# An earlier norm product, one affine per copy of v, and a projection between key transposes and scores

## The edit

In the product order of TensorE the norm's matmul moves from behind v's second block to behind the first group of that block (group 4 of 0 to 15), and the third projection from the end of each chunk moves ahead of the next chunk's scores, behind the key transposes. In ScalarE's order the root moves from behind copy 8 of v to behind copy 6, and the eight affines, two behind each of the copies 12 to 15 before, stand one behind each of the copies 9 to 15 and one behind the last. No instruction is added or taken away.

```diff
@@ TensorE, mixer @@
                     m.then_inc(full, 1)
+                    if nb == 1 and c == 0:
+                        norm_sum(late_norms("M", t)[0])
                 done_with(t, "in", 4 + nb, f)
-                if nb == 1:
-                    norm_sum(late_norms("M", t)[0])
                 if nb == 2:
                     k_tokens(0, None)
                     scores(0, None)
@@ TensorE, a chunk @@
                 if c < 3:
                     k_tokens(c + 1, "high")
+                project(*next(fill), bank="high")
+                if c < 3:
                     scores(c + 1, "high")
-                project(*next(fill), bank="high")
@@ ScalarE, copies of v @@
-                if i == 8:
+                if i == 6:
                     root(late)
-                if i >= 12:
-                    if late == (0, 2) and i == 12:
+                if i >= 9:
+                    if late == (0, 2) and i == 9:
                         e.wait_ge(s_mods, 5)
-                    affine(late, 2 * i - 24)
-                    affine(late, 2 * i - 23)
+                    affine(late, i - 9)
+            affine(late, 7)
```

## The program it belongs to

```python
h = modulate(rms_norm(x, norm_mix[l]), sh2, sc2)      # per channel: scale and shift
q, k, v, g, u, a_r, a_p = jnp.split(h @ w_in[l], split_pts, axis=-1)
qh, kh = rope(q), rope(k) * RET_DK ** -0.5            # 4 heads of 256
vh = v.reshape(B, S, 4, 512)
ret = head_group_norm(retention_chunkwise(qh, kh, vh), ret_gn_w[l])  # chunks of 128
y_r = (silu(g) * ret) @ w_ret_branch[l]
y_p = causal_multiscale_pool(u, pool_lin[l], pool_scale[l]) @ w_pool_branch[l]
merged = sigmoid(a_r) * y_r + sigmoid(a_p) * y_p
x = x + g2 * (merged @ w_out[l])
# retention of one chunk:
scores = (qi @ ki.T) * inner_decay
out = scores @ vi + (qi * q_decay) @ state
state = chunk_decay * state + (ki * k_decay).T @ vi
```

## Where the time went without the edit

| what | value |
|---|---|
| median of three runs | 3622.24 us |
| the profiled execution, time and span | 3615.6 us, 3614.2 us |
| TensorE matmul busy | 3493.2 us (97%) |
| VectorE busy | 1677.4 us (46%) |
| ScalarE busy | 1049.8 us (29%) |
| GpSimd busy | 645.4 us (18%) |
| granted TensorE clock, mean of each core | 0.996 to 0.997 |
| chain that ended last, TensorE's share | 89% |

### Profiler output for the unedited kernel

One profiled execution on the slowest core, in us unless ns is written; L12 is line 12 of the kernel. 1 busy time (PEld: TensorE's weight loads), 2 busy tenths in 40 slices (PEclk: granted clock), 3 DMA queues, 4 the chain that ended last, 5 costly groups with the idle time before them and its releaser, 6 DMA issues.

```text
span 3614.2 us, 49331 instructions; the slowest of 8 cores (3606.4 to 3614.2 us)
## 1 busy us (share of the span) xinstructions
PE 3493.2 (97%) x16805; PEld 1602.9 (44%) x16805; DVE 1677.4 (46%) x2490; ACT 1049.8 (29%) x1594; POOL 645.4 (18%) x537
## 2 busy tenths in 40 slices
PE   2999999999999999999999999999999999999998
PEld 0444444444444444444444444444444444444443
DVE  5332463563246564655456455555533333333332
ACT  2221221312134051423415052341502222322331
POOL 1111020110132212223222222322201001110110
PEclk9999999999999999999999999999999999999999
DMA  9998979984563737556463734645254554555543
GB/s 228 198 177 210 196 197 225 178 258 165 169 208 120 227 105 216 163 157 198 126 218 101 225 136 153 199 131 206 111 198 148 189 201 164 197 194 188 204 158 131
DMA packets 135631, 647.97 MB, mean 179 GB/s; under 512 B 12000, under 2 KB 22368, under 8 KB 84064
## 3 DMA queue, kind: packets, MB, share of 16 engines
q1 hardware_dynamic: 104624, 588.73, 49.5%
q0 software_dynamic: 30768, 56.10, 12.0%
HBM read 644.26 MB, written 112.20 MB: 209 GB/s over the span
## 4 chain that ended last, share of the span: by engine, by line
PE 89%; DMA 4%; issue 2%; ACT 2%; DVE 1%; POOL 1%; SPq 0%; DVEq 0%; ACTq 0%; POOLq 0%
PE ps L436 31%; PE ps L511 20%; PE ps L445 16%; PE ps L626 6%; PE ps L583 5%; DMA arena<-ada_w 3%; PE ps L639 3%; PE ps L650 3%; PE ps L550 1%; PE ps L561 1%; POOL arena L1357 1%; PE ps L545 1%; PE ps L570 1%; DMA arena<-x 1%; ACT arena L979 1%
## 5 line engine op out<-in xcount | busy, mean ns | idle before, releaser
L436 PE MATMUL ps<-arena 128*128 128x512 bf16 x5632 | 1229.3, 381 | 44.4 <-DMA arena<-s 36.7
L436 PEld LDWEIGHTS ps<-arena 128*128 128x128 bf16 x5632 | 552.6, 98 | 717.3 <-issue 59.2
L511 PE MATMUL ps<-arena 128*128 128x512 bf16 x3584 | 807.4, 379 | 9.9 <-DVE arena L1228 4.1
L445 PE MATMUL ps<-arena 128*128 128x512 bf16 x2816 | 612.0, 379 | 0.0
L1090 DVE TENSOR_TENSOR arena<-arena,ps 128x512 bf16<-128x512 f32 x352 | 240.4, 685 | 714.4 <-PE ps L436 646.9
L511 PEld LDWEIGHTS ps<-arena 128*128 128x128 bf16 x3584 | 346.7, 98 | 423.4 <-issue 19.4
L1357 POOL TENSOR_TENSOR arena<-arena 128x512 f32<-128x512 f32 x184 | 250.1, 1385 | 1374.1 <-DVE arena L1032 1155.1
L858 ACT ACTIVATE arena<-ps 128x512 f32<-128x512 f32 x352 | 210.0, 597 | 832.6 <-PE ps L436 801.2
L445 PEld LDWEIGHTS ps<-arena 128*128 128x128 bf16 x2816 | 275.4, 98 | 332.3
L823 ACT ACTIVATE arena<-arena 128x512 f32<-128x512 f32 (+1 forms) x256 | 156.5, 625 | 853.7 <-DMA arena<-x_between 514.2
L1096 DVE SCALAR_TENSOR_TENSOR arena<-ps,arena 128x512 f32<-128x512 f32 x128 | 95.2, 744 | 329.2 <-PE ps L445 329.2
(11 more groups left out here) (81 smaller groups left out, 2308.1 us busy)
## 6 DMA issues: line engine op xcount, KB each, us to landing
arena<-s_in SPq DMA_DIRECT2D x144, 1024.0 KB, 5.8
arena<-s SPq DMA_DIRECT2D x132, 1024.0 KB, 6.2
arena<-s SPq DMA_DIRECT2D x96, 704.0 KB, 4.4
arena<-ada_w SPq DMA_DIRECT2D x72, 512.0 KB, 13.4
x_between<-arena SPq DMA_DIRECT2D x32, 1024.0 KB, 10.5
arena<-x_between SPq DMA_DIRECT2D x32, 1024.0 KB, 10.4
arena<-s_r SPq DMA_DIRECT2D x32, 1024.0 KB, 7.7
s<-ffn_w POOLq DMA_DIRECT2D x22, 1024.0 KB, 21.2
```

The source lines that it names most:

```text
L436: i = e.matmul(psf(f), lhsT=w[:, dc, c0:c0 + 128], rhs=hT[t % 2][:, dc, :], start=dc == 0, stop=dc == 7)
L445: i = e.matmul(psf(f), lhsT=w[:, s, :], rhs=hidden(s), start=s == 0, stop=s == NS - 1)
L511: m = e.matmul(psf(f), lhsT=held[name][:, dc, i % 4 * 128:(i % 4 + 1) * 128], rhs=h[:, dc, :], start=dc == 0, stop=dc == 7)
```

## On the chip

About level: a run takes 0.33% less time than it did.

The kernel took 3612.8 us (median of nine executions), against 3623.62 us for the kernel before in the same comparison. Four of the nine of each kernel took 3656 us or more, after the change with one die at a lower granted clock, and are left out of the comparison; the other five have the medians 3610.27 and 3622.24 us. That is 12.0 us or 0.33% less: ratio 0.9967, 95% interval 0.9954 to 0.9981.

A forecast was written before the change was run, and what follows sets the result against it. TensorE sets the mixer's pace, so its standstills count: 7.4 us go, of 3.2 us some 0.7 stays, less about 0.8 us for norm products, that is 9 us, fill nothing; forecast 3613 us, range 3608.5 to 3619.5.

The forecast's parts named there:

- The heads' products (the first products of a chunk) waited for the last copy of v: TensorE's heads' products in the mixer: 7.4 us of waits for the copy of v on ScalarE would go.
- The sum of 9 us for the end of v: Mixer gain: 7.4 us go, all but some 0.7 of the gate projection's 3.2 us, less about 0.8 us.
- The 0.8 us set aside for norm products: Deduction of about 0.8 us for eight moved norm products, each waiting at most a tenth or two for the squares' sum.
- Two affines behind each copy make ScalarE fall behind: End of v: paired affines behind the last four copies delay ScalarE; last copy starts at 1491.96, last product ended near 1489.8.
- 0.56 + 0.81 us of work: ScalarE's copy plus one affine per group of v, claimed to fit in 1.73 us if the norm is early enough.
- The fill "brings nothing": Projection moved between key transposes and scores: expected no gain, as it takes the scores' bank and waits the same 0.45 us.
- The predicted move of the wait: The scores' 7.1 us of waits for the gate's activation would only change line, to the moved projection.
- The way to the slower side: Norm product waits a microsecond per mixer, copies stall as before, half a microsecond per 24 chunks: about 3634 us; slower 0.05.

## Looking back

### Why the prediction was right

The prediction was 3613 us with a range of 3608.5 to 3619.5, and the time was 3612.8 us. The main cause is the one that it named, the late last copies of v: the heads' products waited 7.4 us for them before and not at all after. Part of the mechanism was another than it said. That the figure was met to 0.2 us is luck: the sum was 9 us less, while the medians compared fell by 12.0 us (3622.24 to 3610.27 us; 0.33%, interval 0.19% to 0.46%), and the mixers, the stage with the change, by 12.7 to 14.5 us on a core.

**The heads' products (the first products of a chunk) waited for the last copy of v: right, and nearly all of the gain.** On core 5, whose granted clock stayed at its upper level through the mixers of both kernels, the stretch from v's first matmul to the heads of the first chunk fell by 10.8 us over eight mixers (255.70 to 244.86 us), of 12.7 us in all. Of the rest, 0.6 us came in the first mixer, where a projection's wait for the gate's activation went, and 1.4 us from the moved projection (the "fill"). With the earlier norm and the spread affines alone, the fill left where it was, the mixers took 1655.0 us on that core, against 1666.6 before and 1653.9 with the whole change.

**The sum of 9 us for the end of v: 1.8 us too small, from reading the idle time as the price.** It took 7.4 us of waits of the heads' products and 2.5 us of the gate projection's, less 0.8 us for the norm products. The heads started 1.26 us earlier in an ordinary mixer (2.99 us behind the gate projection before, 1.73 after), while the wait listed there was 1.10 us. Matmul records are 379 ns long and start 216 ns apart, so the end of the last record hides 0.16 us of each standstill. The 0.8 us set aside for norm products that wait for their sum were not needed either: in the third mixer the moved product starts at 1475.66, 0.05 us behind the 40 matmuls ahead of it.

**"Two affines behind each copy make ScalarE fall behind": right in effect, incomplete in cause.** With the norm moved ahead and the affines left in pairs, nothing was gained (waits 7.4 us as before, mixers 1666.6 to 1668.6 us): GpSimd, which makes the affines' inputs, filled its two buffers, stood for 3.69 us, and then fed the pairs at about 1.23 us a product, 2.40 us to a copy where TensorE needs 1.73. With the early norm, the same pairs and eight buffers in place of two the mixers took 1655.3 to 1655.8 us. With the eight buffers but the late norm they took 1661.6 to 1663.7 us. So the limit was GpSimd, which started late and then made two products to a copy. The change works because it starts both the norm and the affines earlier, which lets GpSimd's eight products run over seven copies and not over four. Both parts of it are needed: the affines spread without the earlier norm brought 4.0 us of 11.6.

For that pace, the Trainium skill, "GPSIMD Engine Reference", section 3.1, has about 2.6 cycles an element for a two-input `tensor_tensor`, and reckons with 1.2 GHz. An estimate from that page is 512 x 2.6 / 1.2 = 1109 ns; the 1.23 us of the trace (eight products in 9.86 us) lie above it and decide.

**"0.56 + 0.81 us of work" for a copy and an affine: too much, without harm.** With the products made ahead, the two affines between two copies take 1.43 us from the start of the first to the next copy, 0.715 us each where a record is 0.81 us long. The Trainium skill, "ScalarE: Activation LUTs", section "What ACT_TABLE_LOAD costs", says that back-to-back activations overlap by about 93 ns; the 0.81 - 0.715 = 0.095 us here agrees. Either way one affine per copy fits into the 1.73 us of a group of v.

**The fill "brings nothing": nearly right.** The predicted move of the wait happened: 7.1 us in 16 waits before the scores became 7.1 us in 16 waits before a projection, for the same bank. What the prediction did not see is a gain of 1.4 us in the stretch from the third to the fourth chunk: alone, the fill shortened the mixers by 1.1 us on core 5, above all in the two mixers that make no key transposes there.

**The way to the slower side did not come about, and its sum does not add up.** A microsecond of wait for each of eight norm products and half a microsecond for each of 24 chunks are 20 us, which gives 3642 us and not about 3634. The moved norm product waited 0.05 us in the third mixer, and no wait of the heads is listed after the change.

**A part that the prediction did not have is the clock.** On six cores the mixers fell by 13.9 to 14.5 us, on the two whose clock had not fallen before the change by 12.7 and 13.0 us (see the last section). The stage ahead of the mixers, which is the same code, ended anywhere between 1008.9 and 1024.8 us, and this scatter of single cores goes into the slowest one; so the interval of the time, 7 to 17 us, cannot tell these figures apart.

### What to carry to other kernels

A consumer that is late behind its copies may be waiting for a third engine: look at what ends the idle time between its instructions, and whether that engine stood still earlier for want of a buffer. Starting a chain earlier helps only if every link has room to run ahead; either the consumer takes its share earlier, or the producer gets more buffers. Here the early norm alone left the mixers at 1666.6 us or more; with either of the two beside it they took about 1655 us. Moving work into a wait for a bank does not help when the moved work takes the same bank in the rotation: count the turns before expecting a gain.

### What the runs showed of the hardware that was not expected

One mixer had the longest standstill, the gate projection that takes the bank of v's last copy. It comes in the fifth mixer. Before the change it lasted 2.8 us, and on six of the eight cores TensorE's granted clock fell within about a microsecond of its end. Core 7 in windows of 5 us (us, busy us of TensorE, weight loads, VectorE, ScalarE, GpSimd, then granted clock, DMA share, GB/s):

```profile
1900.00:1905.00 5.00, 5.00 (x25) 2.16 (x22) 0.00 (x0) 4.16 (x7) 4.41 (x4) 1.00 0.31 131
1905.00:1910.00 5.00, 2.18 (x8) 0.82 (x8) 0.00 (x0) 4.02 (x6) 3.94 (x4) 0.89 0.47 139
1910.00:1915.00 5.00, 5.00 (x19) 2.09 (x18) 3.48 (x10) 2.59 (x4) 1.05 (x3) 0.77 0.60 100
1915.00:1920.00 5.00, 5.00 (x25) 2.19 (x23) 4.08 (x9) 4.95 (x7) 0.00 (x0) 1.00 1.12 207
```

Single matmuls there took up to 634 ns in place of 379, that is, for some of them the clock was at its lower level, 1.2 of 2.4 GHz. Core 7 lost 1.35 us behind the same wait as core 5, which kept its clock: the two stretches from the gate projection to the heads of chunk 1 took 2.51 + 17.20 us on core 7 and 1.72 + 16.64 us on core 5. After the change the standstill is 0.8 to 1.0 us, and no core shows the fall there. That is why the six cores gained more, 13.9 to 14.5 us, than the 12.7 to 13.0 us of cores 5 and 6. With the projection alone moved, where the 2.8 us stayed, cores 0, 3 and 6 lost the clock again (core 0 was at 0.62 and 0.70 in two windows of 5 us), and the other five kept it. At 2.2 us, seven cores of eight lost it with eight buffers for GpSimd and the late norm, and one of eight with the affines spread behind the late norm. No core lost it at 0.8 to 1.3 us, in three kernels. So the length of this one standstill does not decide it; what does stays open.
